# Second layer's expert weights: two neighbouring feature rows per partition, one run for both

**Trace summary.** How to read it: one execution, slowest core, us unless ns; L and a number is a source line. 1 busy time by engine, 2 the same in 40 slices (tenths; PEclk the granted TensorE clock), 3 DMA queues, 4 the chain that set the end, 5 groups by cost and what they waited for, 6 DMA issues and landing times.

```text
span 3118.0 us, 36796 instructions
## 1 busy us (share of the span) xinstructions
PE 2623.2 (84%) x13179; PEld 1795.4 (58%) x13179; DVE 2053.8 (66%) x2388; ACT 1359.9 (44%) x2079; POOL 455.1 (15%) x468
## 2 busy tenths in 40 slices
PE   5999997897958999999996679888994987777773
PEld 3778785666746777777774568765672322222221
DVE  2999997876458998999995799997753211111112
ACT  5221334535647787887785522426351221121111
POOL 0220005530023010000000110015300000000000
PEclk8999998998968999999998799999996999999997
DMA  7765210025578999999997323110258999999996
GB/s 263 241 220 176 65 42 27 14 95 194 180 274 290 385 375 380 377 380 382 371 377 258 106 71 100 48 41 14 86 186 343 403 400 402 400 402 405 401 405 261
DMA packets 257917, 766.99 MB, mean 246 GB/s; under 512 B 19118, under 2 KB 107246, under 8 KB 257806
## 3 DMA queue, kind: packets, MB, share of 16 engines
q1 hardware_dynamic: 234951, 702.10, 59.5%
q0 software_dynamic: 16160, 57.81, 6.2%
q10 hardware_dynamic: 6695, 5.60, 0.5%
HBM read 727.66 MB, written 37.78 MB: 245 GB/s over the span
## 4 chain that ended last, share of the span: by engine, by line
PE 50%; DVE 23%; DMA 12%; SPq 8%; ACT 4%; issue 2%; POOL 0%; DVEq 0%; ACTq 0%; POOLq 0%
PE PS L1016 24%; DVE cacc L1749 10%; DMA wraw<-in_exp_w_gate 7%; SPq L668 7%; PE PS L974 6%; PE PS L775 5%; PE PS L1063 4%; DVE acc L1699 3%; PE PS L795 2%; PE PS L702 2%; DVE wlow L1715 2%; PE PS L958 1%; PE PS L850 1%; DMA wraw<-in_exp_w_down 1%; DVE Y L1815 1%
## 5 line engine op out<-in xcount | busy, mean ns | idle before, releaser
L1981 DVE TENSOR_TENSOR wlo<-wr,whi 128x1408 fp32r<-128x1408 f32 (+1 forms) x427 | 593.8, 1453 | 52.7 <-ACT whi L1482 52.7
L1482 ACT CAST whi<-wr 128x1408 fp32r<-128x1408 f32 (+1 forms) x432 | 508.1, 1241 | 44.2 <-PE PS L1016 38.1
L1749 DVE SCALAR_TENSOR_TENSOR cacc<-vT,par,cacc 128x783 f32<-128x783 f32 (+1 forms) x464 | 429.1, 925 | 14.2
L1063 PE MATMUL PS<-wraw,selF 128*64 128x512 f32 (+1 forms) x1536 | 330.1, 571 | 100.7 <-DMA wraw<-in_exp_w_up 60.3
L775 PE MATMUL PS<-uhi,whigh 128*128 128x512 f32 (+1 forms) x896 | 319.7, 357 | 36.5 <-DVE wlow L1715 21.8
L775 PE MATMUL PS<-uhi,wlow 128*128 128x512 f32 (+1 forms) x896 | 314.7, 351 | 0.0
L775 PE MATMUL PS<-ulo,whigh 128*128 128x512 f32 (+1 forms) x896 | 314.4, 351 | 0.0
L1063 PEld LDWEIGHTS PS<-wraw,selF 128*64 128x64 f32 x1536 | 103.7, 138 | 318.4 <-issue 179.7
L2055 DVE TENSOR_TENSOR gB<-PS,gB 64x1408 f32<-64x1408 f32 x16 | 25.9, 1617 | 358.4 <-ACT gB L1553 358.4
L2299 POOL TENSOR_TENSOR eps<-masks 128x1 f32<-128x1 f32 x64 | 39.7, 620 | 1353.4 <-DVE idg L1975 969.4
L775 PEld LDWEIGHTS PS<-uhi,whigh 128*128 128x128 f32 x896 | 174.1, 194 | 75.4 <-issue 27.7
(11 more groups left out here) (299 smaller groups left out, 4645.1 us busy)
## 6 DMA issues: line engine op xcount, KB each, us to landing
wr<-in_exp_w_gate SPq DMA_DIRECT2D x128, 704.0 KB, 7.3
wr<-in_exp_w_up SPq DMA_DIRECT2D x128, 704.0 KB, 7.4
wr<-in_exp_w_down SPq DMA_DIRECT2D x176, 512.0 KB, 5.5
wraw<-in_exp_w_gate SPq DMA_DIRECT2D x64, 1408.0 KB, 22.8
wraw<-in_exp_w_up SPq DMA_DIRECT2D x64, 1408.0 KB, 24.4
wraw<-in_exp_w_down SPq DMA_DIRECT2D x80, 1024.0 KB, 21.0
aslot<-in_ada_w SPq DMA_DIRECT2D x44, 1024.0 KB, 8.2
whalf<-in_w_in SPq DMA_DIRECT2D x80, 512.0 KB, 4.0
```

Of the source, the lines that this page charges most:

```text
L1063: m = pe.matmul(dst(kk, b, w), x_[kk], wraw[:, slot + kk, f:f + w], start=first, stop=last[kk])
L1482: act.copy(whi[:, slot, 0:width], wr[:, slot, 0:width]).then_inc(S("hi_made"), 1)
L1749: chain(STT(a, vT[:, j, v0 + k + 1:v0 + k + 1 + vw], tap(k + 1), a, ALU.mult, ALU.add))
L1981: TT(wlo[:, slot, 0:width], wr[:, slot, 0:width], whi[:, slot, 0:width].bitcast(F32), ALU.subtract).then_inc(S("lo_made"), 1)
```

**Starting point.**

| | value |
|---|---|
| median of 3 runs | 3121.82 us |
| profiled execution | 3119.7 us |
| its span | 3118.0 us |
| PE busy (matmul) | 2623.2 us, 84% |
| DVE busy | 2053.8 us, 66% |
| ACT busy | 1359.9 us, 44% |
| second layer's gate loads | x64, 1408 KB each, 22.8 us from issue to landing |
| second layer's up loads | x64, 1408 KB each, 24.4 us |
| second layer's down loads | x80, 1024 KB each, 21.0 us (and x16 of 512 KB) |
| DMA packets of 8 KB or more | 111 of 257917 |
| 2400 to 2600 us | DMA share 0.99, 388 GB/s, PE busy 172.22 us, clock 0.97 |
| 2600 to 2800 us | DMA share 1.02, 401 GB/s, PE busy 155.40 us, clock 1.00 |
| 2800 to 3000 us | DMA share 1.02, 403 GB/s, PE busy 153.62 us, clock 0.99 |

**Task.**

```python
D_MODEL, SEQ, CTX_LEN, DEPTH = 1024, 512, 256, 2
N_EXPERTS, CAPACITY_FACTOR, D_EXPERT = 16, 2, 1408          # all float32

def adaln(cond, ada_w, ada_b):
    return jnp.split(jax.nn.silu(cond) @ ada_w + ada_b, 6, axis=-1)

def expert_choice_ffn(u, router_w, w_gate, w_up, w_down):
    b, n, d = u.shape
    cap = max(1, CAPACITY_FACTOR * n // N_EXPERTS)
    affinity = jax.nn.softmax((u @ router_w).astype(jnp.float32), axis=-1)
    gate, idx = lax.top_k(jnp.swapaxes(affinity, 1, 2), cap)
    sel = jax.vmap(lambda ub, ib: ub[ib])(u, idx)
    hdn = jax.nn.silu(jnp.einsum('becd,edf->becf', sel, w_gate)) * jnp.einsum('becd,edf->becf', sel, w_up)
    out = jnp.einsum('becf,efd->becd', hdn, w_down) * gate[..., None]
    y = jax.vmap(lambda ib, ob: jnp.zeros((n, d), ob.dtype).at[ib.reshape(-1)].add(ob.reshape(-1, d)))(idx, out)
    return y.astype(u.dtype)

# in reference(), for each layer i
    u = rms_norm(x, moe_pre_g[i]) * (1.0 + sc2) + sh2
    x = x + g2 * rms_norm(expert_choice_ffn(u, router_w[i], exp_w_gate[i], exp_w_up[i], exp_w_down[i]), moe_post_g[i])
```

**Change tried.** In the second layer partition p takes the feature rows 2p and 2p+1 of a group of 256, which lie side by side in memory. A gate or up transfer writes both rows of a partition as one run of 2816 floats (11264 bytes). The down blocks get a buffer `wdown` of their own without gaps, in the same memory, so that a down transfer is one run of 2048 floats (8192 bytes). What is multiplied with them follows: the transposes of `sel` and of the second layer's router input take every second column (`columns`), the router's weights are loaded in the same order, and so are the second layer's shift and scale (a strided transpose of `arow`), their biases and the norm's gain (two more parameter loads into `prowP` and four more small transposes).

```diff
--- before.py
+++ after.py
@@ -249,7 +249,7 @@
         return got, off
 
     (junk,), _ = tmp(0, [("junk", [P, D])])
-    (prow, prowB), _ = tmp(14 * 1024, [("prow", [P, 4, P]), ("prowB", [P, P])])
+    (prow, prowB, prowP), _ = tmp(14 * 1024, [("prow", [P, 4, P]), ("prowB", [P, P]), ("prowP", [KD, 2, 2 * P])])
     (pre5, acc5), _ = tmp(0, [("pre5", [P, 2, W5 + 2 * g5]), ("acc5", [P, 3, W5])])
     (grow,), rows_end = tmp(27 * 1024, [("grow", [2 * KD, P])])
     off = B0
@@ -314,7 +314,8 @@
     zro = at("zro", [P, D], o)
     ob = moe("ob", [SL, 2, D])
 
-    wraw = at("wraw", [P, UNITS, FE], W0)
+    wraw = at("wraw", [P, GU, FE], W0)
+    wdown = at("wdown", [P, JF, D], W0 + GU * FE * 4)
     r0 = W0 + UNITS * FE * 4 + KD * SL * 4
     hT, gB, uB, oB = (at(n, sh, r0 + off) for n, sh, off in (
         ("hT", [P, JF, CL], 0), ("gB", [CL, FE], JF * CL * 4), ("uB", [CL, FE], JF * CL * 4 + FE * 4),
@@ -392,6 +393,10 @@
     def rows_bank(main, n):
 
         return 4 * ((n // 2 + (n == len(main) - 1)) % 2)
+
+    def columns(paired, k):
+
+        return slice(k // 2 * 2 * P + k % 2, (k // 2 + 1) * 2 * P, 2) if paired else slice(k * P, (k + 1) * P)
 
     def wo_order(m):
 
@@ -472,6 +477,10 @@
                 ap = src[1].rearrange("(t p) -> t p", p=P)
                 r = COL_NEXT[what]
                 queue.dma_start(prowB[r:r + ap.shape[0], :], ap).then_inc(sem("par_in"), 16)
+            queue.dma_start(prowP[:, 0, :], ada_b[1, 3 * D:5 * D].rearrange("(m n) -> m n", n=2 * P)).then_inc(
+                sem("par_in"), 16)
+            queue.dma_start(prowP[0:KD // 2, 1, :], moe_pre_g[1].rearrange("(m n) -> m n", n=2 * P)).then_inc(
+                sem("par_in"), 16)
 
     def scan(d):
         ctx_first = list(range(NCT)) if d == 0 else list(range(NCT))[::-1]
@@ -511,7 +520,7 @@
     count(NT * KD - KD, "woh_made wol_made")
     count(KD, "vhi_made")
     count(KD + 2, "vlo_u2_made")
-    count(23 * 16, "par_in")
+    count(25 * 16, "par_in")
     count(16 * NT, "out_stored")
     count(4 * 16, "gpb_in")
     count(16, "rw_in xr_in0 xr_in1 xr_in2 yt_in0 yt_in1 yt_in2")
@@ -652,7 +661,8 @@
                             if late:
                                 sp.wait_ge(*W("pair_used", gate_pair(e - 1, p) + 1))
                             src = w[L, bass.ds(e, 1), 2 * m * P:2 * (m + 1) * P, :]
-                            sp.dma_start(wraw[:, 2 * p:2 * p + 2, :], src.rearrange("o (b p) n -> (o p) b n", b=2)).then_inc(
+                            sp.dma_start(wraw[:, 2 * p:2 * p + 2, :].rearrange("p b n -> p (b n)"),
+                                         src.rearrange("o (p b) n -> (o p) (b n)", b=2)).then_inc(
                                 S(loaded(p)), 16)
 
                 def raw_down(e, late):
@@ -665,7 +675,8 @@
                             for i in range(2):
                                 sp.wait_ge(*W(f"xn_out{i}", 16 * len(main) // 2))
                             sp.wait_ge(*W("u2T_done", len(main)))
-                        sp.dma_start(wraw[:, GU + 2 * d:GU + 2 * d + n, 0:D], src[:, 2 * d:2 * d + n, :]).then_inc(
+                        sp.dma_start(wdown[:, 2 * d:2 * d + n, :].rearrange("p j n -> p (j n)"),
+                                     src[:, 2 * d:2 * d + n, :].rearrange("p j n -> p (j n)")).then_inc(
                             S(loaded(KD + d)), 16)
 
                 if L:
@@ -742,15 +753,19 @@
                     if L and n == 3:
                         pe.wait_ge(*counter(L - 1)("dn_free", NE + 1))
                     if kind == "par":
-                        pe.wait_ge(*W("par_in", 16 * (23 if L == 0 else 18)))
+                        pe.wait_ge(*W("par_in", 16 * (25 if L == 0 else 18)))
                         for t, w in enumerate((P, P, P, COLS - 3 * P)):
                             m = tr(PS[:, 2 * u, t * P:t * P + w], prow[0:w, t, :], w)
                     elif kind == "parB":
                         m = tr(PS[:, 2 * u, 0:COLS_NEXT], prowB[0:COLS_NEXT, :], COLS_NEXT)
+                        for b in range(2):
+                            for v, n_, c0 in ((0, KD, COL_NEXT["ada_b"] + 3 * KD), (1, KD // 2, COL_NEXT["moe_g"])):
+                                m = tr(PS[:, 2 * u, c0 + b:c0 + 2 * n_:2], prowP[0:n_, v, b:2 * P:2], n_)
                     elif kind == "adaT":
                         pe.wait_ge(sem("arow_ready"), i + 1)
                         for q in range(4):
-                            m = tr(PS[:, 2 * u, q * P:(q + 1) * P], arow[:, i % 2, q * P:(q + 1) * P], P)
+                            m = tr(PS[:, 2 * u, q * P:(q + 1) * P],
+                                   arow[:, i % 2, columns(PARTS[i][0] and PARTS[i][1] in (3, 4), q)], P)
                     elif kind == "gT":
                         pe.wait_ge(sem("gcol_ready"), i + 1)
                         la, si = GATE_PARTS[i]
@@ -924,7 +939,7 @@
                     if n % 2:
                         pe.wait_ge(*W("u2_ready", n if n < len(main) - 1 else n - 1))
                     for k in range(KD):
-                        m = tr(PS[:, b + k // 4, (k % 4) * P:(k % 4 + 1) * P], xn2[:, n, k * P:(k + 1) * P], P)
+                        m = tr(PS[:, b + k // 4, (k % 4) * P:(k % 4 + 1) * P], xn2[:, n, columns(L, k)], P)
                     m.then_inc(S("u2T_done"), 1)
 
                 def router_logits(n):
@@ -1055,12 +1070,12 @@
                     if not first:
                         down(1 - par, e - 1, 7, JF)
 
-                def pair_product(e, p, slot, dst, x_, widths, first, last):
+                def pair_product(e, p, rows, slot, dst, x_, widths, first, last):
 
                     pe.wait_ge(*W(loaded(p), 16 * e + 16))
                     for b, (f, w) in enumerate(widths):
                         for kk in range(len(x_)):
-                            m = pe.matmul(dst(kk, b, w), x_[kk], wraw[:, slot + kk, f:f + w], start=first, stop=last[kk])
+                            m = pe.matmul(dst(kk, b, w), x_[kk], rows[:, slot + kk, f:f + w], start=first, stop=last[kk])
                     m.then_inc(S("pair_used"), 1)
 
                 def raw_gate_up(e):
@@ -1071,7 +1086,7 @@
                             if m == 0 and mi == 1 and (not isinstance(e, int) or e):
                                 pe.wait_ge(*W("hT_act", e))
                                 pe.wait_ge(*W("hT_dve", e))
-                            pair_product(e, 2 * m + mi, 2 * (2 * m + mi),
+                            pair_product(e, 2 * m + mi, wraw, 2 * (2 * m + mi),
                                          lambda kk, b, w: PS[CL * kk:CL * kk + CL, 3 * mi + b, 0:w],
                                          [selF[:, 2 * m + kk, 0:CL] for kk in range(2)], FB,
                                          m == 0, [m == KD // 2 - 1] * 2)
@@ -1079,13 +1094,13 @@
                 def raw_down(e, lo, hi):
                     for d in range(lo, hi):
                         j, n = 2 * d, min(2, JF - 2 * d)
-                        pair_product(e, KD + d, GU + j, lambda kk, b, w: PS[CL * kk:CL * kk + CL, 6 + b, 0:w],
+                        pair_product(e, KD + d, wdown, j, lambda kk, b, w: PS[CL * kk:CL * kk + CL, 6 + b, 0:w],
                                      [hT[:, j + kk, :] for kk in range(n)], [(0, 512), (512, 512)],
                                      j == 0, [j == JF - 1, j == JF - 3])
 
                 def raw_sel_transposes():
                     for k in range(KD):
-                        m = tr(PS[:, 3 - k // 4, (k % 4) * CL:(k % 4 + 1) * CL], sel[0:CL, k * P:(k + 1) * P], CL)
+                        m = tr(PS[:, 3 - k // 4, (k % 4) * CL:(k % 4 + 1) * CL], sel[0:CL, columns(L, k)], CL)
                     m.then_inc(S("selT_done"), 1)
 
                 def raw_h_transposes():
@@ -2260,7 +2275,11 @@
                 pool.wait_ge(sem("gp_out"), 4 * 16)
                 for st in range(2):
                     pool.dma_start(gpb[:, st, :], gp_d[L, 0, st, :].partition_broadcast(P)).then_inc(S("gpb_in"), 16)
-                pool.dma_start(rw[:], router_w[L].rearrange("(k p) e -> p k e", p=P)).then_inc(S("rw_in"), 16)
+                if L:
+                    pool.dma_start(rw[:].rearrange("p (m b) e -> p m (b e)", b=2),
+                                   router_w[L].rearrange("(m p b) e -> p m (b e)", p=P, b=2)).then_inc(S("rw_in"), 16)
+                else:
+                    pool.dma_start(rw[:], router_w[L].rearrange("(k p) e -> p k e", p=P)).then_inc(S("rw_in"), 16)
                 if L:
                     pool.wait_ge(*counter(L - 1)("out_stored", 16 * NT))
                 for n, t in enumerate(main):
```

**Estimate beforehand.** The prediction took the second layer's experts to be bound by the weight stream, with the DMA engines full. It summed 3121.8 - 21.5 (faster stream) + 0.7 (two parameter loads) to 3101 us, range 3090 to 3116 us.

**Effect.** About level: a run takes 0.25% less time than it did.

After the change the kernel took 3113.43 us (median of 13 runs, 3110.03 to 3115.74) against 3121.11 us (13 runs, 3119.69 to 3122.81) before: a ratio of 0.9975, with a 95% interval of 0.9968 to 0.9982. That is 7.7 us less where 20.8 were forecast.

What follows compares the result with a forecast made beforehand.

Steps and rivals of the forecast that it cites:

- What bounds the stage: Second layer's experts: bound by the weight stream, DMA share 1.01 to 1.03; TensorE's waits almost all for weights, 124.6 us.
- The price of a run: Second layer's weight stream: some 13 ns per run; doubled runs save 23 us, some 21.5 us of it on the path.
- the prediction's line: Weight transfers per engine: 215 ns for 5632 bytes, 160 for 4096, so 27.9 bytes per ns plus some 13 ns per run.
- the way to a slower kernel: Second layer: 409 to 422 GB/s already a ceiling, small gathers and scatters wait longer, next expert's rows late; about 3125 us.
- The start: Parameter queue at the start: two more small loads stand last, one takes 0.32 us to issue, so about 0.7 us more.
- its terms of 13 and 9 us: Second layer's weight stream: gate and up take 427 us instead of 440, down 216 instead of 225; given as 23 less.

**Why the prediction was wrong.**

The forecast was 3101 us: 21.5 us off the weight stream of the second layer's experts and 0.7 us more at the start. Measured were 3113.43, faster as forecast, but by 7.7 us instead of 20.8.

- **What bounds the stage: right.** The stream of weights set the pace before and after. The DMA engines stayed full (share 1.01 to 1.03 before, 1.00 to 1.01 after), and of the 124.6 us that TensorE waited for weights 102.2 remained.
- **The price of a run: mis-sized, and this is the main cause.** The prediction took the difference between the 416 to 422 GB/s of 5632-byte runs and the 409 to 410 of 4096-byte runs as a cost of 13 ns per run, and expected 432 and 427 GB/s from doubled runs; that is 1.43 us per expert (an expert's time is that between the copies of two successive gate products). The stretches afterwards show 424 to 429 and 420 to 421 GB/s, and an expert takes 43.57 instead of 44.34 us: 0.77 us less, an estimated 11.5 us over the fifteen experts whose weights stream while products run, instead of 21.5. With 8 KB transfers in place of the gathers and scatters of both kernels the gain was 0.99 us, so 9.5 ns per run saved (104 runs fewer per engine and expert), not 13.
- **Why 13 ns did not hold.** Rates so close to each other do not fix a price: with 416 GB/s alone the prediction's line gives 9 ns per run, with 422 alone 17. And what a run takes on its engine isn't what the stream takes. In the traces of the kernels before and after without gathers and scatters two runs of 5632 bytes took 440 ns on average and one of 11264 took 427, 13 ns less as forecast; but with it the DMA share fell from 1.02 to 1.01 (2600 to 3000 us). A share above 1 says that the times of an engine's runs overlap, so a part of the 13 ns must have lain beside the neighbouring run already; this is argued from the share and not shown by a run.
- **What a run costs is largely where it begins.** All destination rows began 192 bytes past a multiple of 256. With the old short runs merely moved by 64 bytes onto such a multiple, an expert took 43.37 us, less than with the long runs, and the kernel 3108.54 us against 3121.51. With the changed kernel moved likewise it took 43.11 us. So doubling the runs was worth 0.77 us per expert at the old address and 0.26 us on the multiple: 0.51 of the 0.77 us came from making half as many runs that begin off it. Such a start costs 4.1 to 4.5 ns per run (0.97 us over 216 short runs per engine, 0.46 us over 112 long ones), and the trace shows it in the run itself: 4096 bytes took 163.5 ns on average at the old address and 159 on the multiple. Rows 512 bytes further apart at the same residue changed nothing (3121.72 us), and the reading order in memory gave nothing either (43.93 us per expert with the new order, 43.96 with the old, both with short runs and rows 64 bytes further apart). The Trainium skill ("DMA: Bandwidth & Descriptors", "How a descriptor splits into AXI transactions") says that transactions begin on 256-byte boundaries and that the bytes from the boundary below up to a descriptor's start are fetched unused and still cost time. It says so of reads; here the destination shows the effect, and by an estimate from that page 192 bytes at the 26.4 bytes per ns of an engine in the changed kernel without gathers (17.3 MB in 40.92 us over 16 engines) would be 7 ns, where 4.5 were measured.
- **Longer runs disturb what runs beside them: named, but only as the way to a slower kernel, and left out of the sum.** It happened at two places. Ahead of the first product the store of the normalised rows waited 17.34 instead of 11.50 us beside the first expert's weights, and the first product came 4.1 us later after it. With only those first loads back in short runs the wait was 11.86 us and the kernel took 3109.41 us, 10.8 less than the kernel before instead of 7.7. On the multiple the long runs held the store up as much (17.07 us). In the steady stream gathers and scatters landed after 8.2 and 8.4 us instead of 7.2 and 7.4 and cost the stream 2.65 instead of 2.43 us per expert. The Trainium skill ("DMA: Bandwidth & Descriptors", "Queues, rings and completion order") says that an engine changes between queues only after a whole packet, of several descriptors. The 17.34 us in place of 11.50 fit that, if a packet holds as many runs when they are long; no run here shows the packets.
- **The start: right in size.** Two more parameter loads of 0.32 us each were forecast at 0.7 us; the first copy that needs all parameters came at 24.08 instead of 23.26 us (medians of six profiled kernels with these loads and five without, which range from 23.93 to 24.56 and from 23.18 to 24.04).
- **The sum.** Stream -11.5, first product 4.1, start 0.8: an estimated -6.6 us, where the medians differ by 7.7 and the two profiled executions by 4.0; single runs of the changed kernel spread from 3110.03 to 3115.74. Of the 13.1 us that the forecast had too much the price of a run explains an estimated 6.6 (0.44 us over fifteen experts), the dearer gathers and scatters 3.3 (0.22 us over fifteen) and the late first product 4.1; that is 14.0, as near as the spread lets it come. Two slips in the prediction's own sum are small beside that: its terms of 13 and 9 us make 22 and not 23, and the eleventh down block, alone in its transfer, keeps its run of 4096 bytes, so that 104 runs per engine and expert fall away and not 108.

Three things stay open. Short runs in rows 64 bytes further apart, of which one in four began on a multiple of 256, gave 0.38 to 0.41 us, more than a quarter of the 0.97 us; other residues, perhaps multiples of 128, may be partly as good, and no run here shows it. The traces show that the time goes into the run itself, but not what in the engine spends the 4 ns. And no run joins the moved buffer with short first loads, so what both give together is not shown.

**What to carry to other kernels.**

When a stream of large transfers is the bound, look at the byte address at which its rows begin before its layout is rebuilt: moving a buffer by 64 bytes was worth 13 us here, more than the rebuilt layout, and with both kernels on the multiple the rebuilt layout was worth 1.1 us, no more than the spread of the runs. A rate difference between two sizes of run isn't yet a cost per run; one run that changes the length alone would have shown it. And long runs made the small transfers beside them wait longer, so the loads in front of a latency-bound chain (here stores, zeroing, gather) may be better kept short.

**What was not expected of the hardware.**

- Runs whose destination began 192 bytes past a multiple of 256 cost 4.1 to 4.5 ns more each, even at 4096 to 11264 bytes; moved onto the multiple, short runs reached 43.37 us per expert, ahead of runs twice as long off it (43.57).
- Beside weights in runs of 11264 and 8192 bytes the wait for a 512 KB store in another queue rose from 11.50 to 17.34 us; with the same bytes in runs of 5632 and 4096 it was back at 11.86.
- One gather and one scatter per expert take 2.4 to 2.7 us from the stream (44.34 against 41.91 us), though the 0.52 MB of the two (64 rows of 4 KB each) would take 1.3 us at 410 GB/s.
